# Two more raw weight slots for the second feed-forward stage of a decoder block, in buffers that are dead by then

### What does this kernel compute?

```python
def _swiglu(x, w_gate, w_up, w_down):
    return (jax.nn.silu(x @ w_gate) * (x @ w_up)) @ w_down
...
    for l in range(DEPTH):
        h = h + 0.5 * _swiglu(_rms(h, ffn1_norm[l]), ffn1_w_gate[l], ffn1_w_up[l], ffn1_w_down[l])
        u = _rms(h, mix_norm[l]) @ w_in[l]
        ...  # q, k, v, two conv inputs; q and k are normalised per head
        for window, dilation in DILATED_PATTERNS:
            o, lse = _dilated_causal_attn(q, k, v, window, dilation)
        ...  # the three patterns are merged by their softmax weights
        conv = _conformer_conv(ca, cg, conv_w[l], conv_b[l], conv_ln_g[l], conv_ln_b[l])
        h = h + jnp.concatenate([attn, conv], axis=-1) @ w_out[l]
        h = h + 0.5 * _swiglu(_rms(h, ffn2_norm[l]), ffn2_w_gate[l], ffn2_w_up[l], ffn2_w_down[l])
```

### Which lines change?

The key norms' buffer `spread` and the query buffer `qtok` become one tile, `turned`; the accumulator `acc` and the tile `along`, which holds the mask table at the end, become another, `scales`. Each is large enough for a unit, and the stream gets a raw slot in each. The first waits for the last key transpose, the second for the last masked score. Both stand right behind `tmp` in the first round of slots and in the cycle, and the order of the others in the cycle changes. The squares of the last norm are written to `ysq` instead of `spread`.

```diff
 H_UNIT = [3, 4, 0, 1, 2]
 R_H, R_TMP = RAW, RAW + len(H_UNIT)
-RAW_SLOTS, SPLIT_SLOTS = R_TMP + 1, SPLIT + KH_FREED + XH_FREED
+R_SPREAD, R_SCALES = R_TMP + 1, R_TMP + 2
+RAW_SLOTS, SPLIT_SLOTS = R_SCALES + 1, SPLIT + KH_FREED + XH_FREED
...
 RING = [(U_FFN2 + i) % RAW for i in range(RAW)]
-RAW_FIRST = [R_TMP] + RING + [R_H, R_H + 1]
-RAW_CYCLE = [R_TMP, RING[0], RING[1], R_H + 2, RING[2], RING[3], R_H + 3, R_H, R_H + 4, R_H + 1]
+RAW_FIRST = [R_TMP, R_SPREAD, R_SCALES] + RING + [R_H, R_H + 1]
+RAW_CYCLE = [R_TMP, R_SPREAD, R_SCALES, RING[0], R_H + 2, RING[1], RING[2], R_H + 3, RING[3], R_H, R_H + 4, R_H + 1]
...
-        acc = sb("acc", [P, 2, HALF])
-        spread = sb("spread", [P, KW])
+        scales = sb("scales", [P, 4, HALF])
+        acc, along = scales[:, 0:2, :], scales[:, 2:4, :]
+        turned = sb("turned", [P, KW + ATT])
+        spread, qtok = turned[:, 0:KW], turned[:, KW:KW + ATT]
...
-        along = sb("along", [P, 2, HALF])
-        qtok = sb("qtok", [P, ATT])
...
             if r == R_TMP:
                 return flat(tmp, 0, UNIT)
+            if r == R_SPREAD:
+                return turned[:, 0:UNIT]
+            if r == R_SCALES:
+                return flat(scales, 0, UNIT)
             return wraw[:, r, :] if r < RAW else flat(h, 0, UNIT, H_UNIT[r - R_H] * UNIT)
...
                     sp.wait_ge(ks["stat"], PAIRS)
                     sp.wait_ge(qs["lo"], 1)
+                elif RAW_OF[n] == R_SPREAD:
+                    sp.wait_ge(ks["turn"], PAIRS)
+                elif RAW_OF[n] == R_SCALES:
+                    sp.wait_ge(s_masked, HEADS)
                 elif n >= U_FFN2:
                     sp.wait_ge(t_done, probs_before(RAW_OF[n]))
...
-                nc.scalar.activation(spread[:, 0:512], hq[:, c * 512:(c + 1) * 512], ACT.Square,
+                nc.scalar.activation(ysq[:, :, :].rearrange("p a n -> p (a n)"), hq[:, c * 512:(c + 1) * 512], ACT.Square,
                                      accum_out=sm[:, S_N3 + c:S_N3 + c + 1]).then_inc(n3["sq"], 1)
```

### What did one profiled run look like?

How to read it: one execution, slowest core, us unless ns; L and a number is a source line. 1 busy time by engine, 2 the same in 40 slices (tenths; PEclk the granted TensorE clock), 3 DMA queues, 4 the chain that set the end, 5 groups by cost and what they waited for, 6 DMA issues and landing times.

```text
span 788.7 us, 11152 instructions; the slowest of 8 cores (776.9 to 788.7 us)
## 1 busy us (share of the span) xinstructions
PE 765.0 (97%) x4512; PEld 729.3 (92%) x4512; DVE 443.4 (56%) x758; ACT 298.6 (38%) x444; POOL 117.9 (15%) x92
## 2 busy tenths in 40 slices
PE   4999999999999999999999999999999999899997
PEld 4899999999999999999999999988999878688886
DVE  4765363534346363534536352498964559787772
ACT  5742312221131222113122211476434648876660
POOL 1310000010000101000010102666742000000000
PEclk9999999999999999999999999998999999988888
DMA  8436131122113112211311220325442107999960
GB/s 229 139 84 184 54 107 54 54 71 90 54 54 108 54 54 81 78 56 54 107 54 54 87 74 1 108 54 144 130 127 73 54 0 232 302 306 336 321 235 27
DMA packets 26418, 88.52 MB, mean 112 GB/s; under 512 B 2944, under 2 KB 5248, under 8 KB 26368
## 3 DMA queue, kind: packets, MB, share of 16 engines
q1 hardware_dynamic: 26224, 87.46, 36.0%
q10 hardware_dynamic: 144, 0.36, 0.2%
HBM read 87.28 MB, written 0.52 MB: 111 GB/s over the span
## 4 chain that ended last, share of the span: by engine, by line
PE 88%; DVE 6%; ACT 3%; DMA 1%; SPq 1%; issue 1%; POOL 0%; DVEq 0%; ACTq 0%; POOLq 0%
PE ps L1117 29%; PE ps L1119 28%; PE ps L1118 28%; DVE xl L798 2%; DMA h<-in_xT 1%; DVE acc L397 1%; PE ps L1272 1%; DVE wl L786 1%; DVE xl L786 1%; DVE h L845 1%; PE ps L1361 1%; ACT wh L488 0%; ACT xh L497 0%; PE ps L1281 0%; PE ps L1445 0%
## 5 line engine op out<-in xcount | busy, mean ns | idle before, releaser
L1117 PE MATMUL ps<-xh,wh 128*128 128x352 f32 (+1 forms) x832 | 268.8, 323 | 10.5 <-DVE xl L798 10.3
L1118 PE MATMUL ps<-xl,wh 128*128 128x352 f32 (+1 forms) x832 | 267.4, 321 | 0.0
L1119 PE MATMUL ps<-xh,wl 128*128 128x352 f32 (+1 forms) x832 | 267.2, 321 | 0.0
L1117 PEld LDWEIGHTS ps<-xh,wh 128*128 128x128 f32 x832 | 157.8, 190 | 10.8 <-issue 10.3
L488 ACT ACTIVATE wh<-wraw 128x1024 fp32r<-128x1024 f32 x110 | 111.3, 1047 | 123.4 <-PE ps L1119 115.2
L1118 PEld LDWEIGHTS ps<-xl,wh 128*128 128x128 f32 x832 | 157.9, 190 | 0.0
L1119 PEld LDWEIGHTS ps<-xh,wl 128*128 128x128 f32 x832 | 157.8, 190 | 0.0
L1117 PE MATMUL ps<-kh,wh 128*128 128x352 f32 x352 | 114.0, 324 | 0.1
L1118 PE MATMUL ps<-kl,wh 128*128 128x352 f32 x352 | 113.2, 322 | 0.0
L1119 PE MATMUL ps<-kh,wl 128*128 128x352 f32 x352 | 113.2, 322 | 0.0
L786 DVE TENSOR_TENSOR wl<-wraw,wh 128x1024 fp32r<-128x1024 f32 x86 | 102.3, 1220 | 11.9 <-ACT wh L488 11.9
(11 more groups left out here) (197 smaller groups left out, 878.8 us busy)
## 6 DMA issues: line engine op xcount, KB each, us to landing
wraw<-in_stream SPq DMA_DIRECT2D x120, 512.0 KB, 4.5
h<-in_stream SPq DMA_DIRECT2D x31, 512.0 KB, 10.1
tmp<-in_stream SPq DMA_DIRECT2D x7, 512.0 KB, 9.7
h<-in_xT SPq DMA_DIRECT2D x8, 352.0 KB, 9.5
wraw<-in_stream SPq DMA_DIRECT2D x4, 256.0 KB, 6.2
out<-hq SPq DMA_DIRECT2D x2, 256.0 KB, 2.1
along<-in_table ACTq DMA_DIRECT2D x1, 352.0 KB, 3.2
consts<-in_smalls SPq DMA_DIRECT2D x1, 81.0 KB, 2.1
```

The lines of the kernel that those rows point to most:

```text
L1117: nc.tensor.matmul(o, lhs_hi, rhs_hi, start=start, stop=False)
L1118: nc.tensor.matmul(o, lhs_hi, rhs_lo, start=False, stop=False)
L1119: return nc.tensor.matmul(o, lhs_lo, rhs_hi, start=False, stop=stop)
```

### How fast was the old version?

| | |
|---|---|
| time, median of 3 runs (lowest to highest) | 783.57 us (783.1 to 783.64) |
| profiled execution, slowest core (7) | 788.7 us, granted clock 0.973 |
| profiled execution, core 0 | 781.4 us, granted clock 0.993 |
| TensorE busy, core 7 | 765.0 us, 97% |
| VectorE, ScalarE, GpSimd busy, core 7 | 443.4, 298.6, 117.9 us |
| moved by DMA, core 7 | 88.52 MB, mean 112 GB/s |

### What happened to the run time?

Change in run time: -0.3%.

The kernel with the change took 781.33 us (median of 6 runs, 779.89 to 782.26), the kernel before 783.61 us (783.09 to 785.18): ratio 0.997, 95% interval 0.996 to 0.998. Timed again later it took 779.41 us (11 runs) beside 782.27 us (22 runs): ratio 0.9962, interval 0.9950 to 0.9974. So the change takes off 2.3 to 2.9 us, where 3.2 was forecast; that would be a ratio of 0.9959, just outside the first interval and inside the second.

A forecast was written before the change was run, and what follows sets the result against it. The prediction took the weight loads to bound the second feed-forward; 1.05 MB moved into idle queue time saves 3.2 us at 330 GB/s, and 783.6 - 3.2 = 780.4 us, with a range of 778.8 to 783.4.

The forecast's parts named there:

- 3.2 was forecast: Second feed-forward: the full load stretch carries 2 x 0.524 = 1.05 MB less, at 330 GB/s 3.2 us.
- The loads set the pace in the stage before the change: Second feed-forward: a chunk's six units load in 9.5 us, its 36 matmuls take 7.9; loads slower by 1.6 us a chunk.
- Two units move into an idle stretch, and the full stretch carries 1.05 MB less: Before the second feed-forward's full stretch: new slots come free while the queue is empty, taking two units, worth 3.2 us.
- The ring slots are released by the same splits, so the stretch starts when it did: Start of the full load stretch: ring slots wait for the same splits as before, so its start does not move.
- All of TensorE's 8.0 us of waits come from late units, so all of 3.2 us can be taken: TensorE's waits for the turned low part: 8.0 us from late units, above 3.2 us, so the end follows.
- The slower side, VectorE falling behind and a queue held back by later splits: Second feed-forward: VectorE falls behind, reused slots hold the queue back two splits, 1.07 us each: 785.7 us; slower: chance 0.06.
- A smaller gain: A core where TensorE and not the loads sets the end: about 782.5 us; no chance of its own given.

### Why was the prediction right in its direction and too large in its size?

The main cause of the outcome: with two more raw slots SyncE has issued more units of the second feed-forward when it has to stop, at 672 us, for 8 us, behind the split of the eighth unit. More weights are there when TensorE runs ahead of the loads, the loads leave the path on most cores (six of eight in one profiled execution, five of eight in another), and the kernel ends on TensorE's and VectorE's own time, 2.4 to 2.8 us sooner on cores at the same granted clock. Three runs show it from both sides. With the new slots filled late, so that no unit lands early but 19 and not 17 are issued ahead of the stop, the gain was 2.3 to 2.5 us. With two units early but 17 issued ahead of the stop it was none (0.2 us less to 0.6 more). With the slots joining at 695 us, behind the stop, the ratio was 0.9994 (0.9981 to 1.0007). The last two hold the merged buffers and the moved squares too, so these are worth nothing in themselves.

By bytes, in one profiled execution each, on its cores at a granted clock of 0.995 or 0.996: what was moved from 651 to 693 us, plus the early units. The sum is shown for one core, at 0.996; the last column compares the medians:

| | one core | all such cores, MB | medians, against before |
|---|---|---|---|
| before | 243 x 22 + 312 x 20 = 11.6 MB | 11.6, 11.7 | |
| the change | 260 x 22 + 283 x 20 + 1.05 MB = 12.4 MB | 12.4, 12.4, 12.7 | +0.8 MB |
| new slots filled late | 258 x 22 + 336 x 20 = 12.4 MB | 12.4, 12.8 | +0.9 MB |
| new slots used once | 233 x 22 + 250 x 20 + 1.05 MB = 11.2 MB | 11.2, 11.7, 11.7, 12.2 | +0.1 MB |
| new slots from 695 us | 255 x 22 + 303 x 20 = 11.7 MB | 11.6, 11.6, 11.7, 11.8, 12.0 | 0.0 MB |

Single cores scatter by up to 1 MB, so only the medians are compared. 0.8 MB at 325 GB/s is 2.5 us.

Point by point:

- **The loads set the pace in the stage before the change.** Right. TensorE, idle for 1.9 of the 20 us from 740 on, is busy for 20.00 after, and no load stands on the chain of core 0. The margin was put too high: a chunk was said to take TensorE 7.9 us, from 36 matmuls at the pace of 91 in 20 us, but the 91 hold the transposes too. Four chunks after the change take 33.65 us (721.73 to 755.38 on core 0), 8.4 each, so the loads, at 9.5, were slower by 1.1 us a chunk and not by 1.6.
- **Two units move into an idle stretch, and the full stretch carries 1.05 MB less.** The units did land at 617 and 644 us, but this step failed. The stretch was not full: between 680 and 700 us the share read 0.95 to 0.96 while 295 to 296 GB/s were moved (cores 2 and 0), against 333 to 335 from 700 to 720. And the early units empty the queue sooner, unless their slots are used again ahead of the stop. The change, with 18 issued where 19 were possible, ran at 262 to 293 GB/s from 673 to 693 us, and so kept about 0.8 of its 1.05 MB. That the time still came out near the forecast is in part luck: to land early was neither needed (filled late, the slots gained as much) nor enough (used once, they gained nothing).
- **The ring slots are released by the same splits, so the stretch starts when it did.** Right for the first round: the ring's first load was issued at 651.39 us before and 651.55 after, on cores at the same clock. What was missed is the second round and SyncE's stop behind the eighth split, at 672 us in both.
- **All of TensorE's 8.0 us of waits come from late units, so all of 3.2 us can be taken.** Wrong, and this is why the full 3.2 us were not had. That sum was core 0's, at 0.993; on two cores at 0.995 and 0.996 it was 6.0 and 5.6. With half the bytes loaded, 2.7 us were left on every core, at the start of the stage, where VectorE splits three units ahead of the low part that TensorE waits for. So late units accounted for about 3 us of these waits on such cores, and the floor with half the bytes lay 2.3 to 2.5 us under the kernel before: no order of the loads can be expected to give much more. The 3.2 us stood beyond that floor. Core 0 itself, from whose rows the forecast was made, did lose more: its waits fell from 8.0 to 3.1 us and its span from 781.4 to 777.6, in one execution of each kernel.
- **The slower side, VectorE falling behind and a queue held back by later splits.** The queue was held back, as the 262 to 293 GB/s against 287 to 312 before show, but the two early units and the one more issued ahead of the stop outweighed it. VectorE, at 18.65 of 20 us busy from 700 to 720, did not stop TensorE, which was busy for all of it. A smaller gain had been allowed for where TensorE and not the loads sets the end; that is what the floor shows for most cores.

A reordered pair of slots, which lets the 19th unit go ahead of the stop, had landed 12.7 and 13.0 MB by 693 us on two cores at 0.996 and yet brought no more than the change did (2.2 to 2.7 us against 2.4 to 2.8), as the floor says it must.

What stays open: the first timing of the change gave 2.3 us and the second 2.9. Their intervals overlap; the spans by clock in the first (778.1 at 0.993, 16 cores) lie 1.0 us above those of the second (777.1), with no spans by clock of the kernel before, over all runs, beside them. Why some cores of the change keep a load on the chain and others do not was not shown.

### What carries over to other kernels?

Count the loads that are issued when the issuing engine first stops, and not only those that land early: here a new slot paid if it added a load ahead of that stop. Filled early, it had to be used again before the stop; filled late, its first load was enough. To let the in-order issuer meet a free slot before a taken one added one more load here, but no time. Read how full a queue is by the bytes per second beside its best stretch. Before pricing a removed transfer, look for the floor under it, which loading half the bytes shows in one run.

### What did the runs show of the hardware?

In this kernel the DMA share hardly tells a thinning queue from a full one. In the kernel before it was 0.95 on core 2 from 673 to 693 us at 312 GB/s; with two more units issued by then, the same window read 1.00 at 336 (core 4, the new slots filled late), 0.48 MB more.

A core can be served much faster for a moment. Core 5 after the change, behind its lull:

```profile
681.00:683.00 2.00, 2.00 (x10) 1.66 (x9) 2.00 (x3) 1.89 (x5) 0.00 (x0) 1.00 0.21 84
687.00:689.00 2.00, 0.92 (x6) 0.76 (x6) 0.98 (x3) 1.99 (x4) 0.00 (x0) 1.00 1.04 422
```

422 GB/s there and 406 in the next 2 us, against 317 to 340 in the windows of 20 us from 700 to 760 us with a share of 0.99 or more: so, as far as windows of 2 us can be trusted (this one's share reads 1.04), the core's own DMA engines are not what holds it to those. The Trainium skill, page "HBM Reference", section "Specifications (TRN2)", gives each core of a pair that shares an HBM domain about 358 GB/s when both stream. The full stretches here lie some 5 to 11% under that.

The spans of cores whose clocks are near full spread by more than the change is worth, and the spread goes with the granted clock: 779.9 us at 0.993, 776.6 at 0.998 in the kernel before. Part of it arises at the start. Cores 0 and 3 of the kernel before, second window of 20 us:

```profile
20.00:40.00 20.00, 18.06 (x109) 17.65 (x107) 14.06 (x22) 15.26 (x28) 5.17 (x6) 0.91 0.36 122
```

```profile
20.00:40.00 20.00, 19.35 (x123) 18.36 (x122) 14.66 (x23) 15.66 (x29) 5.14 (x6) 1.00 0.38 128
```

0.91 is a mean of the two levels, 1.2 and 2.4 GHz, on the core that was idle longer (18.06 of 20 us busy against 19.35). The time of the kernel is that of its slowest core, so an effect of 0.3% is best read on cores at the same clock.
